# One of five row tiles of a residual addition goes from VectorE to GpSimd

**Profiler page.** How to read it: one execution, slowest core, us unless ns; L and a number is a source line. 1 busy time by engine, 2 the same in 40 slices (tenths; PEclk the granted TensorE clock), 3 DMA queues, 4 the chain that set the end, 5 groups by cost and what they waited for, 6 DMA issues and landing times. The chain is left out here.

```text
span 1398.8 us, 30373 instructions
## 1 busy us (share of the span) xinstructions
PE 1319.4 (94%) x11346; PEld 1264.1 (90%) x11346; DVE 777.9 (56%) x1525; ACT 628.6 (45%) x1409; POOL 474.8 (34%) x399
## 2 busy tenths in 40 slices
PE   5999999999899999999999988599998999999996
PEld 5999999999899998999999988598897988979995
DVE  4444335453445433454436244667979979697534
ACT  4333333333334333333335244358667766664422
POOL 0555323554223552234542213002424344162011
PEclk9999999999999998999999999699999999999998
DMA  5574342653335632438532252354463735644251
GB/s 187 150 212 107 102 108 84 200 149 95 89 96 162 188 98 76 112 123 253 131 97 74 77 170 61 105 148 129 115 191 97 205 115 162 184 141 116 76 169 65
DMA packets 313416, 182.64 MB, mean 131 GB/s; under 512 B 75232, under 2 KB 302256, under 8 KB 312880
## 3 DMA queue, kind: packets, MB, share of 16 engines
q1 hardware_dynamic: 313264, 180.64, 45.2%
HBM read 155.01 MB, written 46.41 MB: 144 GB/s over the span
## 5 line engine op out<-in xcount | busy, mean ns | idle before, releaser
L1417 POOL TENSOR_TENSOR wlo<-w,whi 128x1024 fp32r<-128x1024 f32 x95 | 228.7, 2407 | 470.5 <-ACT whi L1060 470.4
L897 PE MATMUL at_proj<-uhi,whi 128*128 128x272 f32 x1536 | 338.0, 302 | 5.4 <-issue 2.8
L897 PE MATMUL at_proj<-uhi,wlo 128*128 128x272 f32 x1536 | 321.4, 291 | 0.0
L897 PE MATMUL at_proj<-ulo,whi 128*128 128x272 f32 x1536 | 320.9, 291 | 0.0
L1060 ACT ACTIVATE whi<-w 128x1024 fp32r<-128x1024 f32 x95 | 100.7, 1060 | 368.3 <-PE at_proj L897 333.4
L897 PEld LDWEIGHTS at_proj<-uhi,whi 128*128 128x128 f32 x1536 | 243.6, 192 | 8.6 <-issue 3.7
L897 PEld LDWEIGHTS at_proj<-ulo,whi 128*128 128x128 f32 x1536 | 245.6, 192 | 0.0
L897 PEld LDWEIGHTS at_proj<-uhi,wlo 128*128 128x128 f32 x1536 | 243.9, 192 | 0.0
L1892 PE MATMUL sd_proj<-uhi,whi 128*128 128x272 f32 x768 | 168.2, 300 | 4.7 <-DVEq L2305 2.2
L1892 PE MATMUL sd_proj<-uhi,wlo 128*128 128x272 f32 x768 | 159.4, 289 | 0.0
L1892 PE MATMUL sd_proj<-ulo,whi 128*128 128x272 f32 x768 | 159.4, 289 | 0.0
(11 more groups left out here) (307 smaller groups left out, 2310.8 us busy)
## 6 DMA issues: line engine op xcount, KB each, us to landing
w<-in_attn_w_in_dram SPq DMA_DIRECT2D x88, 512.0 KB, 4.3
w<-in_ssd_w_in_dram SPq DMA_DIRECT2D x40, 512.0 KB, 4.2
w<-in_attn_w_out_dram SPq DMA_DIRECT2D x16, 512.0 KB, 4.1
sd_h<-in_state_ssm_dram SPq DMA_DIRECT2D x16, 512.0 KB, 6.5
sd_bc<-acs_p SPq DMA_DIRECT2D x16, 512.0 KB, 5.3
out_s_ssm_dram<-sd_h SPq DMA_DIRECT2D x16, 512.0 KB, 3.4
w<-in_ssd_w_out_dram SPq DMA_DIRECT2D x16, 512.0 KB, 4.1
at_k_cache<-in_cache_kv_w_dram SPq DMA_DIRECT2D x384, 16.0 KB, 2.8
```

The lines of the kernel that those rows point to most:

```text
L897: last = pe.matmul(proj[:, r, h, 0:HALF], a[:, r, kk * P:(kk + 1) * P], b[:, kk, h * HALF:(h + 1) * HALF], start=(kk == 0 and a is whi and ...
L1417: pool.tensor_tensor(wlo[:, r], w[:, r], whi[:, r].bitcast(F32), ALU.subtract).then_inc(wlo_ready, 1)
```

**Starting point.**

| what | us |
|---|---|
| median of three runs | 1395.63 |
| the three runs | 1395.49, 1395.63, 1401.49 |
| the profiled execution, whole time | 1400.61 |
| its span, first to last instruction | 1398.80 |
| TensorE busy in the span | 1319.4 (94%) |
| VectorE busy | 777.9 (56%) |
| Pool busy | 474.8 (34%) |

**Reference program.**

```
def rmsnorm(x, w):
    xf = x.astype(jnp.float32)
    y = xf * lax.rsqrt(jnp.mean(xf * xf, axis=-1, keepdims=True) + NORM_EPS)
    return (y * w.astype(jnp.float32)).astype(x.dtype)
...
        hp = hp + rmsnorm(yp, norm_post[i])
        hs = hs + rmsnorm(ys, norm_post[i])
```

**Change tried.** In the last phase only, tile 2 is taken from VectorE, which now does tiles 0, 1, 3 and 4. Pool does tile 2 in two instructions: it multiplies `rows` in place by the row factor (the per-partition number read as a tile of step 0), waits for its own result by `weighted`, and adds `xt`. Before the first it waits for `x_in`, `weighted`, `weighted_last` and `rstd_ready`. SP stores in the order 0, 1, 3, 4 by `h_ready` and then tile 2 by the new semaphore `pool_h_ready`.

```
+        BY_POOL = 2
+        mine = [i for i in range(TT) if i != BY_POOL]
...
-            for i in range(TT):
-                sp.wait_ge(h_ready, i + 1)
+            for n, i in enumerate(mine + [BY_POOL] if pre is None else range(TT)):
+                if pre is None and i == BY_POOL:
+                    sp.wait_ge(pool_h_ready, 1)
+                else:
+                    sp.wait_ge(h_ready, n + 1)
                 out = dst[0][span[i], :] if i < TT - 1 else dst[1]
                 sp.dma_start(out, xt[0:ROWS[i], i, :]).then_inc(stored, 16)
             sp.wait_ge(stored, 16 * TT)
...
-            for step in range(TT + 3 if pre is not None else TT):
+            for step in range(TT + 3) if pre is not None else mine:
...
+            if pre is None:
+                i, n = BY_POOL, ROWS[BY_POOL]
+                pool.wait_ge(x_in, 16 * TT)
+                pool.wait_ge(weighted, KD - 1)
+                pool.wait_ge(weighted_last, 1)
+                pool.wait_ge(rstd_ready, 1)
+                pool.tensor_tensor(rows[0:n, i, :], rows[0:n, i, :], stats[0:n, 2, i:i + 1].broadcast_to([n, D]), ALU.mult) \
+                    .then_inc(weighted, 1)
+                pool.wait_ge(weighted, KD)
+                pool.tensor_tensor(xt[0:n, i, :], rows[0:n, i, :], xt[0:n, i, :], ALU.add).then_inc(pool_h_ready, 1)
```

More of the change, by code:

```diff
@@ L313, in mix_phase @@
         stat_step, inv_ready, rstd_ready = m.sem("stat_step"), m.sem("inv_ready"), m.sem("rstd_ready")
+        pool_h_ready = m.sem("pool_h_ready")
         h_ready, h_squares, stored = m.sem("h_ready"), m.sem("h_squares"), m.sem("stored")
```

**Outcome.** Change in run time: +0.32%.

The changed kernel took 1400.89 us (median of 14 runs), the kernel before 1397.34 us (14 runs, the three shown ahead of the prediction among them). The ratio is 1.0032, with a 95% interval of 1.002 to 1.0043: about 4.5 us more, between 2.8 and 6.0. The two medians by themselves lie 3.55 us apart (0.25%), inside that interval. The prediction was 3.8 us more, 1399.4 us in a range of 1395.4 to 1405.5.

What follows compares the result with a forecast made beforehand. The prediction took the stores to bound the end, with additions at nearly their pace. Pool and VectorE taking turns (8.86 us), a 0.60 us issue step and 3.66 us to the end cost 3.8 us: 1395.63 + 3.8 = 1399.4, range 1395.4 to 1405.5.

Steps and rivals of the forecast that it cites:

- an addition at no cost: Last phase: even a free VectorE addition gains at most about 0.1 us, since stores need 5.6 us from the first one on.
- the exclusion: Last phase: a VectorE addition with two SBUF inputs and a Pool operation reading SBUF never run at the same time.
- that rival: VectorE and Pool run side by side in the last phase; end as before, 1395.6 us; chance 0.08.
- One at a time: Last phase: VectorE additions and Pool operations stand one behind another, 9.61 us of work less 0.75, thus 8.86.
- four handovers: Last phase: switches between VectorE and Pool, each taking 0.165 us off the summed work.
- Pool's prices: Tile 2 on Pool: multiplication 2.08 us (bounds 1.93 to 2.41), addition 2.41 us.
- the signs named ahead: Changed profile: additions not 1.19 us apart or Pool's first operation over 2.1 us; DMA gap; last store issued near 1398.9.
- The rival of a far slower multiplication: Pool's step-0 multiplication on tile 2 takes from 5.3 us on; at 6 us the time is 1403.3; chance 0.02.
- the other order: Last phase: Pool kept out until VectorE's fourth addition is over; end 3.6 us later than before.
- From the last addition to the end: Last stores: issues 0.60 us apart, then 3.66 us from the last store's issue to the span's end.
- The rival that saw the new median at the level of the highest run: Whole kernel: cost as forecast, but the new median 5.9 us higher, 1405.3 us, 0.7% more; chance 0.20.
- the forecast: Whole kernel: engines take turns in the last phase, 3.8 us slower, 1399.4 us, own range 1399.0 to 1399.8; chance 0.70.

**Why the prediction was right, step by step.**

**What bounds the end.** That an addition at no cost gains nothing is shown: halving three of five took 1.59 us off the additions and left 9.37 us. That the change leaves nothing to gain is shown too: with the exclusion lifted the end took 9.64 us. The prediction put that case at "as before"; it is 0.27 us dearer. The sum for that rival let the full DMA engines move the same bytes in the same time, whatever the order of the stores. In the 5.60 us from the first store on they are as full as before and move less; the kernel before, then the one with the PSUM input:

```profile
1391.62:1397.22 5.60, 0.00 (x0) 0.00 (x0) 3.86 (x4) 0.00 (x0) 0.00 (x0) 0.50 1.01 394
```

```profile
1383.57:1389.17 5.60, 0.00 (x0) 0.00 (x0) 2.64 (x3) 0.00 (x0) 2.25 (x1) 0.50 1.00 371
```

Why the packets take longer with the small store between the large ones was not tried.

**One at a time.** This was read from stretches of another phase, and holds here. Worked out were 9.61 us of work less 0.75 (four handovers and the step between tiles 3 and 4), 8.86. Measured are 8.59: the pieces by themselves are 1.28 + 1.89 + 1.28 + 2.34 + 1.28 + 1.27 = 9.34, less 0.75. The handovers were right; Pool's prices were a little high. One of the signs named ahead, a gap in the DMA's full stretch before the last store, came as two.

**Pool's prices.** The multiplication takes 1.89 us alone; I had taken 2.08 and bounds of 1.93 to 2.41, so that it lies 0.04 below the lower one. The addition takes 2.34 to 2.35, against 2.41 from a row that writes another type. The rival of a far slower multiplication is out.

**The order.** VectorE first, Pool let in at the first boundary, then in turns: as predicted, in both profiles of the changed kernel. The rows behind it were divided (the earlier trace rows have other orders), so this was a choice that came out. Little hung on it: the other order was put at 3.6 us in place of 3.8.

**From the last addition to the end.** The two last issues are 0.38 us apart (1394.17 - 1393.79), not the 0.60 taken from four loads in a row. Against that the last store needs 3.91 us from its issue to the end and not 3.66. With Pool last, where tile 4's store had been issued 4.5 us earlier, it needs 3.58 (12.95 - 9.37, the issue at 1392.65 - 1383.28), so the rest goes with tile 4's store just ahead of it. These two errors nearly cancel. What parts the 13.15 us worked out for the end (1402.57 - 1389.42) from the 12.90 measured is Pool's prices, 8.86 against 8.59.

**The level.** The 3.8 us were added to a median of three runs. With 14 runs that median is 1397.34, 1.7 us higher, and this is more than the 1.5 us that part 1399.4 from 1400.89; the cost came out 0.25 smaller between the medians, 3.55. The rival that saw the new median at the level of the highest run gave 1405.3; the new runs lie at 1396.5 to 1406.56, their median between this rival and the forecast, nearer to the forecast. The stated range took in this rival and that of the engines side by side, from no change to 0.7% more, and 1400.89 lies above the forecast's own 1399.0 to 1399.8, so that the time alone says little for the mechanism; the rows of the last phase and the experiments do. The gain or loss, and not the level, was what the profile could tell: 0.27% foretold, 0.32% (0.2 to 0.43) measured. The prediction also held that nothing under 0.5% can be told from no change; with 14 runs of each, 0.32% could.

**What to carry to other kernels.**

Before you give a second engine part of an elementwise step, ask what both read: Pool operations that read SBUF and VectorE operations with two SBUF inputs stood in line here, and a Pool operation takes longer than the addition that it replaces, so the work was only made longer. A busy engine in the profile may be a waiting one; compare the length of an instruction with that of the same instruction when the other engine rests. And look at what follows the step: here the stores were as slow as the additions, so nothing was to be had even with perfect overlap.

**What the runs showed of the hardware that was not expected.**

- A Pool multiplication whose second input is one number per partition read at step 0 took 1.89 us for 128x1024, a Pool addition of two full tiles 2.34 us, alone each time.
- In the last phase the two engines took turns whenever both had work, also where Pool's next operation had no wait in front of it: in the kernel with two tiles on Pool, Pool's second multiplication took 2.87 us because VectorE, which had waited, went first. In the earlier trace rows a waiting VectorE operation was passed over twice. What decides between the two was not tried.
- SP's two stores that were both ready went out 0.38 us apart, loads in the same queue 0.60 apart.
